# Index scores of the prompt: every fourth head weighted and summed by GpSimd

### What is the reference?

```python
def _index_scores(qi, wi, ki):
    s = jnp.einsum('bthd,bsd->bths', qi, ki, preferred_element_type=jnp.float32) * (IDX_DIM ** -0.5)
    return jnp.einsum('bths,bth->bts', jax.nn.relu(s), wi.astype(jnp.float32)) * (N_IDX_HEADS ** -0.5)
...
    sc = _index_scores(sl(qi), sl(wi), ki)          # a block of 128 queries
    causal = key_pos[None, None, :] <= qpos[None, :, None]
    _, idx = lax.top_k(jnp.where(causal, sc, -jnp.inf), n_sel)
```

### What was edited?

Every fourth head (h = 3, 7, 11, 15) of each block goes to GpSimd, which keeps a sum `scG[j]` of its own: a multiply by the weight, then (but for the first head) an addition to the sum. VectorE skips those heads, and adds `scG[j]` to `scP[:, j]` after its last one. GpSimd does its loads 1, 3 ... 15 before these heads, and 17 to 31 behind them. `scG` lies in free space, its third sum in `rstd`. Two semaphores of a later stage are now shared (`After` adds what they stand at).

```diff
+        scG_ = at(o + 12288 + TB, "scG", [128, 640])
+        scG = [scG_[:, 0:256], scG_[:, 256:640], rstd[:, 0:512]]
...
+        s_ib, s_ic = sem("s_ib"), sem("s_ic")
...
-        s_mh, s_nm, s_nt = sem("s_mh"), sem("s_nm"), sem("s_nt")
+        s_mh, s_nm, s_nt = After(s_ib, 12), sem("s_nm"), After(s_ic, 9)
...
-            for n in range(1, 32, 2):
+            for n in range(1, 2 * KID, 2):
+                kid_load(pool, n)
+            for n in range(3, 48, 4):
+                j, h = n // 16, n % 16
+                S, wt = (j + 2) * 128, wN[:, j + 1, h:h + 1]
+                pool.wait_ge(s_ir, n + 1)
+                if h == 3:
+                    pool.wait_ge(s_kwv, 1)
+                    G.tensor_scalar(scG[j], rel[:, 3, 0:S], wt, None, ALU.mult).then_inc(s_ib, 1)
+                else:
+                    G.tensor_scalar(rel[:, 3, 0:S], rel[:, 3, 0:S], wt, None, ALU.mult).then_inc(s_ic, 1)
+                    pool.wait_ge(s_ic, n // 4 - j)
+                    pool.wait_ge(s_ib, n // 4)
+                    G.tensor_tensor(scG[j], scG[j], rel[:, 3, 0:S], ALU.add).then_inc(s_ib, 1)
+            for n in range(2 * KID + 1, 32, 2):
                 kid_load(pool, n)
...
             for n in range(48):
                 S = (n // 16 + 2) * 128
                 act.wait_ge(s_is, n + 1)
-                w(act, s_ia, n - 3)
+                if n >= 4:
+                    act.wait_ge(*((s_ib, n // 4) if n % 4 == 3 else (s_ia, (n - 4) - (n - 4) // 4 + 1)))
                 A.activation(rel[:, n % 4, 0:S], bank(4 + n % 4, 128, 0, S), ACT.Relu).then_inc(s_ir, 1)
-            act.wait_ge(s_ia, 48)
+            act.wait_ge(s_ia, 36)
+            act.wait_ge(s_ib, 12)
...
             for n in range(48):
+                if n % 4 == 3:
+                    continue
                 j, h = n // 16, n % 16
...
-                dve.wait_ge(s_ia, n + 1)
+                dve.wait_ge(s_ia, n - n // 4 + 1)
+            for j in range(3):
+                dve.wait_ge(s_ib, 4 * j + 4)
+                last = TT(scP[:, j, 0:(j + 2) * 128], scP[:, j, 0:(j + 2) * 128], scG[j], ALU.add)
+            link(last)
```

More of the change, by code:

```diff
@@ L1287, in _ @@
                     act.wait_ge(s_doe, DQ)
-                A.activation(XH[:, k, :], src, ACT.Copy).then_inc(s_mh, 1)
+                A.activation(XH[:, k, :], src, ACT.Copy).then_inc(s_mh.sem, 1)
             hi(Tally(U_OUT), 2, 2)
@@ L1317, in _ @@
                 A.activation(t[:, 0:SEQ], t[:, 0:SEQ], ACT.Identity, bias=adaT[:, 48 + k, 0:1], scale=modA[:, k, 0:1])\
-                    .then_inc(s_nt, 1)
+                    .then_inc(s_nt.sem, 1)
                 act.wait_ge(s_nm, 2 * k + 2)
-                act.wait_ge(s_nt, k + 1)
+                act.wait_ge(*s_nt.at(k + 1))
                 A.activation(XH[:, k, :], t, ACT.Copy).then_inc(s_hh, 1)
@@ L2632, in _ @@
                     d_out(DQ - 1)
-                dve.wait_ge(s_mh, k + 1)
+                dve.wait_ge(*s_mh.at(k + 1))
                 TT(XL[:, k, :], src, XH[:, k, :].bitcast(F32), ALU.subtract).then_inc(s_X, 1)
```

### What does the profiler show before the change?

One profiled execution on the slowest core, in us unless ns is written; L12 is line 12 of the kernel. 1 busy time (PEld: TensorE's weight loads), 2 busy tenths in 40 slices (PEclk: granted clock), 3 DMA queues, 4 the chain that ended last, 5 costly groups with the idle time before them and its releaser, 6 DMA issues.

```text
span 2915.0 us, 52072 instructions
## 1 busy us (share of the span) xinstructions
PE 2724.4 (93%) x19884; PEld 2472.7 (85%) x19888; DVE 1966.1 (67%) x2792; ACT 1186.0 (41%) x2223; POOL 1695.7 (58%) x1974
## 2 busy tenths in 40 slices
PE   5799899999989788998999999999999999999998
PEld 2287388889974557997999999999999999999998
DVE  2224699997877643225777777777777765677786
ACT  2211423333214433125455555555555565444432
POOL 0134244454340054446577777777777778889893
PEclk9999999999999999998999999999999999999999
DMA  8832265553249784442233443334334445434535
GB/s 279 282 97 63 61 187 156 180 180 85 74 128 316 229 249 122 125 133 80 86 105 117 124 123 117 117 113 135 105 115 130 121 143 151 139 109 136 144 120 143
DMA packets 542990, 409.59 MB, mean 141 GB/s; under 512 B 31928, under 2 KB 482132, under 8 KB 542164
## 3 DMA queue, kind: packets, MB, share of 16 engines
q1 hardware_dynamic: 516674, 363.25, 41.7%
q10 hardware_dynamic: 17387, 24.04, 2.7%
q0 software_dynamic: 8704, 19.27, 2.1%
HBM read 372.69 MB, written 34.50 MB: 140 GB/s over the span
## 4 chain that ended last, share of the span: by engine, by line
PE 74%; DVE 12%; POOL 5%; DMA 4%; issue 3%; ACT 2%; ACTq 0%; SPq 0%; DVEq 0%; POOLq 0%
PE ps L2160 32%; PE ps L1548 21%; PE ps L2109 7%; POOL wlo L998 4%; DMA raw<-in_w_ada 3%; PE ps L1582 3%; PE ps L2122 2%; DVE yb L2442 1%; DVE ye L2445 1%; DMA raw<-in_w_down 1%; DVE scP L2339 1%; DVE prod L2426 1%; PE ps L1758 1%; PE ps L1960 1%; PE ps L1714 1%
## 5 line engine op out<-in xcount | busy, mean ns | idle before, releaser
L998 POOL TENSOR_TENSOR wlo<-raw,whi 128x256 fp32r<-128x256 f32 x992 | 966.5, 1006 | 281.8 <-ACT whi L1369 279.8
L949 POOL TENSOR_TENSOR wlo<-raw,whi 128x256 fp32r<-128x256 f32 (+1 forms) x424 | 357.8, 874 | 467.5 <-ACT whi L1048 467.5
L1369 ACT ACTIVATE whi<-raw 128x512 fp32r<-128x512 f32 x620 | 387.8, 630 | 449.6 <-PE ps L2160 203.5
L2160 PE MATMUL ps<-XH,whi 128*128 128x288 f32 x1344 | 398.3, 296 | 6.3 <-POOL wlo L998 6.3
L2160 PE MATMUL ps<-XH,wlo 128*128 128x288 f32 x1344 | 398.3, 296 | 0.0
L2160 PE MATMUL ps<-XL,whi 128*128 128x288 f32 x1344 | 398.1, 296 | 0.0
L1548 PE MATMUL ps<-XH,whi 128*128 128x288 f32 (+1 forms) x1760 | 390.6, 303 | 7.5 <-POOL wlo L949 6.0
L2160 PE MATMUL ps<-x1R,whi 128*128 128x288 f32 x1344 | 397.4, 296 | 0.0
L1548 PE MATMUL ps<-XL,whi 128*128 128x288 f32 (+1 forms) x1760 | 379.0, 296 | 0.0
L1548 PE MATMUL ps<-XH,wlo 128*128 128x288 f32 (+1 forms) x1760 | 377.7, 296 | 0.0
L2109 PE MATMUL ps<-fH,whi 128*128 128x288 f32 x1120 | 335.1, 299 | 25.1 <-POOL wlo L998 19.7
(11 more groups left out here) (405 smaller groups left out, 5576.2 us busy)
## 6 DMA issues: line engine op xcount, KB each, us to landing
raw<-in_w_ada SPq DMA_DIRECT2D x192, 512.0 KB, 4.8
raw<-in_w_up SPq DMA_DIRECT2D x176, 512.0 KB, 4.3
raw<-in_w_down SPq DMA_DIRECT2D x160, 256.0 KB, 3.8
raw<-in_w_in SPq DMA_DIRECT2D x68, 512.0 KB, 5.5
Vp<-in_cache_v POOLq DMA_DIRECT2D x128, 128.0 KB, 4.3
raw<-in_w_out SPq DMA_DIRECT2D x32, 512.0 KB, 4.0
fR<-f_far ACTq DMA_DIRECT2D x28, 576.0 KB, 4.7
f_far<-four SPq DMA_DIRECT2D x40, 288.0 KB, 2.7
```

What stands on the lines that cost most here:

```text
L949: last = G.tensor_tensor(l[:, a:a + width // 4], raw_of(u, m)[:, a:a + width // 4], h[:, a:a + width // 4].bitcast(F32), ALU.subtract)
L998: last = G.tensor_tensor(lp[:, a:a + 256], src[:, a:a + 256], hp[:, a:a + 256].bitcast(F32), ALU.subtract)
L1369: A.activation(w_half(whi, i, p, h), form_of(p)[:, h * 512:h * 512 + 512], ACT.Copy).then_inc(s_hi, 1)
L2160: ins = mm(dst, wt, x(4 * h + k), start=h + k == 0 and wt is a and x is xh, stop=h == 1 and k == 3 and wt is b)
```

### What were the times without the change?

| what | value |
|---|---|
| time, median of 3 (lowest to highest) | 2918.35 us (2912.24 to 2922.84) |
| span of the profiled execution | 2915.0 us |
| TensorE (matmul) busy | 2724.4 us, 93% |
| VectorE busy | 1966.1 us, 67% |
| ScalarE busy | 1186.0 us, 41% |
| GpSimd busy | 1695.7 us, 58% |

### Did it help?

Slower: a run takes 0.57% more time than it did.

The changed kernel took 2932.16 us in the median of six runs (2928.19 to 2938.53), the kernel before, in runs beside it, 2917.39 us (2909.98 to 2922.84). The ratio is 1.0057, with a 95% interval of 1.004 to 1.0073: slower by about 15 us.

A forecast was written before the change was run, and what follows sets the result against it. VectorE bounded the stage before; with the change, GpSimd's loads until 290.8 us plus about 30 us of work end near 321 us, VectorE's last sum by 322 us, 9.5 us later: 2928 us, between 2919 and 2937 us.

The forecast's parts named there:

- GpSimd starts late, behind its loads: In the weighted-addition stage: the last of eight key loads leaves GpSimd at 290.8 us; VectorE runs dry near 285 us.
- GpSimd's work: GpSimd's 12 multiplies and 9 additions, 8064 columns in all, taken as about 30 us, ending near 321 us.
- The guess that a multiply with one input would be cheaper: For GpSimd's multiplies: a one-input multiply may be cheaper than a subtraction, the reason given for taking about 30 us.
- GpSimd works without gaps: Implicit in the sum: GpSimd's heads follow its loads at 290.8 us and end near 321 us, with no idle term.
- the two paces of GpSimd: Four 256-column subtractions in 2.83 or 4.70 us: 22 or 37 us of work, 3 or 17 us more than before.
- Everything behind waits: After the stage, everything waits for TensorE's scores and moves by the same amount, 9.5 us.
- VectorE slowed by GpSimd: In the stage, VectorE pays too: its 512-column multiply-add takes 0.75 us alone and 1.23 us beside GpSimd's subtractions.

### Why was the prediction right, and where it was lucky?

The forecast was 2928 us, between 2919 and 2937 us, with slower as the likeliest; the measured time was 2932 us. The mechanism was right but for one term of the sum that was left out, and that the time came out within 4 us of the forecast is in part luck.

- **GpSimd starts late, behind its loads: right.** It was forecast that GpSimd would issue all its key loads first, that ScalarE would stop at head 7, whose slot only GpSimd can free, and that VectorE would run dry. VectorE was dry for 7.5 us, and GpSimd's first multiply started at 292.2 us. With the last four of its eight loads put behind the heads and nothing else changed, the stage was 8.1 us shorter. This is the largest part of the 14.5 us by which the stage grew from 31.6 to 46.1 us.
- **GpSimd's work: 30 us forecast, 26.4 us measured.** The size came from subtractions of 256 columns at 2.83 and 4.70 us for four, scaled by columns. The guess that a multiply with one input would be cheaper than an operation with two was wrong: at 512 columns the multiplies took 1.56 to 2.04 us, the additions 1.26 to 1.51 us. VectorE's presence doesn't explain that: GpSimd's first multiply, of 256 columns, ran while VectorE stood still and took 0.94 us, against 0.71 us for one of the subtractions.
- **GpSimd works without gaps: wrong, the step that failed.** GpSimd has one slot of the ring, multiplies in place in it and frees it only after its addition. ScalarE's next relu for it then stands between two heads, some 0.8 us each time: 8.9 us idle within 35.4 us. The term was zero in the sum. With the product in a tile of its own and the slot freed after the multiply, the stage was 3.8 us shorter; not 8.9 us, because then VectorE ran without a gap in the last block, at 1.12 us a head, and GpSimd waited for relus whose slots VectorE had not yet freed.
- **The two errors partly cancel, which is the luck:** 9.5 us forecast, less 3.6 us of work, and 8.9 us of gaps more, is 14.8 us, against 14.5 us in the stage and a difference of the medians of 14.8 us (11.7 to 21.3 us by the interval of the ratio). The spread that was given for the two paces of GpSimd, 3 and 17 us, doesn't quite follow from the same sum, which gives about 2 us for 22 us of work and 16.5 us for 37 us.
- **Everything behind waits: right.** From the copy of keys that ends the stage to VectorE's read of the sample scores it is 48.6 us, 48.7 us before: no slack took up the delay there.
- **VectorE slowed by GpSimd: foreseen as a cost, but its weight lay elsewhere.** In the changed kernel VectorE is idle for some 17 us of the 46 us, and none of its multiply-adds is on the chain that ended last while GpSimd works, so its longer operations (0.995 us on average at 512 columns, 0.752 us before) are not what set the end. They matter once the loads are behind the heads and the product has a tile of its own. Then VectorE did 36 heads in 30.2 us, where it had done 48 in 30.85 us, since its multiply-add at 512 columns took 1.053 us instead of 0.752 us. With GpSimd's operations cut to 16 columns in that same kernel it took 0.752 us again, the stage 26.1 us instead of 34.4 us, and the whole kernel 0.9976 of the time of before (0.9963 to 0.9989).

The main cause of the slowdown: GpSimd's sum became what ends the stage. It starts 9.3 us after VectorE's first head, because of loads in front of it in program order, and then turns one slot over with ScalarE, 0.6 to 1.1 us idle a head. With the loads put behind the heads and the product in a tile of its own, the stage took 34.4 us instead of 46.1 us, and the time was 1.0006 of before (0.9996 to 1.0016).

The other question is why even then a quarter less work for VectorE brings nothing. VectorE's 48 heads took 30.85 us before. Its 36 heads take 23.9 us with GpSimd's operations cut to 16 columns, 7.0 us less, but 30.2 us with them at full width: GpSimd's work takes 6.3 of the 7.0 us back. And from the last head to the copy of keys it takes 3.5 us more than before (4.2 us against 0.7 us), for the three last additions and the wait for GpSimd's last sum.

Part of these 3.5 us is a matter of order in VectorE's program, which no run changed. TensorE's transposes, which the copy reads, were done at 312.2 us in that kernel, before VectorE's last head ended at 312.7 us, and the copy doesn't read the prompt's sum. Put right behind the last head, it could start at about 312.7 us and not at 316.96 us. By these rows the stage would then take 30.2 us, and the kernel before with the same move 30.9 us; this is an estimate, not shown.

The Trainium skill, "GPSIMD Engine Reference", section Key points, says that GpSimd shares its SBUF interfaces with VectorE, with contention when VectorE's instruction has two SBUF inputs. VectorE's multiply-add here reads rel and scP, both in SBUF, and the trace agrees that there is contention: 0.752 us at 512 columns beside GpSimd's 16-column operations, 1.053 us beside its full ones. The same section says that elementwise work is structurally about twice as fast on VectorE. Operation by operation the trace agrees: an addition of 512 columns took 0.69 us on VectorE and 1.42 us on average on GpSimd in the changed kernel. But one head at 512 columns cost VectorE 0.75 us alone, in one fused operation, and GpSimd 1.8 us for the multiply and 1.4 us for the addition beside VectorE, over four times as much; so a head is to be priced by the measurement and not by the rule for one operation.

### What carries over to other kernels?

Before work goes to an idle engine, look at what stands in front of it in that engine's program, even if it is only issuing of loads, and count how many slots of the ring it has: with one slot every item also pays for the refill. If the helper's last result comes late, put what others wait for ahead of the step that merges it. Then price the engine that was to be relieved at the pace it has beside the helper, not alone; here its multiply-adds became 31% longer in sum (26.8 us against 20.4 us) for a quarter of its work. And an operation fused on one engine can be two on the other.

### What did the runs show of the hardware that was not expected?

The length of a tiny GpSimd operation hangs on what VectorE does. With GpSimd's operations cut to 16 columns and nothing else changed, its in-place multiply took 0.33 to 0.41 us in the block where VectorE's multiply-adds are 0.485 us long, 0.67 to 0.74 us where they are 0.619 us long, and 0.83 to 0.85 us where they are 0.754 us long (the first multiply of a block, which goes into the sum, took 0.34, 0.46 and 0.59 us), as in its timeline:

```profile
291.29 0.41 POOL L971 TENSOR_SCALAR rel<-rel,wN 128x16 f32<-128x16 f32 x1 [1.25 <-ACT rel L1119]
...
306.49 0.83 POOL L971 TENSOR_SCALAR rel<-rel,wN 128x16 f32<-128x16 f32 x1 [0.79 <-ACT rel L1119]
```

With the loads put behind the heads and the product in a tile of its own as well, the same three multiplies took only 0.33 to 0.40 us in the last block. By the starts of VectorE's operations the long ones began within 0.1 us behind the start of a multiply-add, the short ones 0.1 to 0.2 us before the end of one. That fits a GpSimd operation that waits for a VectorE operation under way to end, but no run here was made to show that, and the spans of GpSimd in the profile are rough.
